# First modulation of a transformer block pair: column tiles by pairs on TensorE, consumed chunk by chunk

### What is the reference?

```python
c_act = jax.nn.silu(c)
mod = (jnp.einsum('bd,dn->bn', c_act, w_ada[l]) + b_ada[l]).reshape(b, N_SUB, 3, D_MODEL)
h = modulate(x, norm_w[l, 0], mod[:, 0, 0], mod[:, 0, 1])   # rms_norm(x, w) * (1 + scale) + shift
x = x + 0.5 * mod[:, 0, 2][:, None, :] * swiglu(h, ffn_w13[l, 0], ffn_w2[l, 0])
```

### What was edited?

All eight tiles go to TensorE, in the order 0, 4, 1, 5, 2, 6, 3, 7, so that a pair p holds 256 columns of shift and the same 256 of scale. Each tile has 8 products with K = 128; the weights are 32 columns (silu of c in one, zeros in the rest), and product k writes to partitions 32*(k % 4) on, so that a bank holds four partial sums. ScalarE copies the bank to GROW, and a product with ones adds up the partials and turns them to columns. Pair 0 is computed before the first strips; pairs 1 to 3 and their turns stand between the chunks of the first strips. VectorE forms MOD, AMOD and the norm for two chunks at a time. x is loaded ahead of c and the tiles; its copies out of the banks alternate between ScalarE and VectorE, and VectorE adds up its squares in place of GpSimd. Three strips are loaded behind the first two tiles, a fourth behind all eight.

```diff
 @sync
+            for i in range(TT):
+                sp.dma_start(XTOK[...], a["x"][...]).then_inc(x_in, 16)
...
+            for n in range(2 * TT):
+                sp.dma_start(first_tile(n).rearrange("p (k n) -> p k n", k=KC), ada(n // 2 + n % 2 * TT)).then_inc(first_in[n], 16)
+                if n == 1:
...
+                    for j in range(LEAD):
+                        load_strip(U_FFN0 + j, j, ...)
+            load_strip(U_FFN0 + LEAD, LEAD, w13[0][:, :, P + FF:2 * P + FF])
 @tensor
-            def modulate(i):
-                pe.wait_ge(pe_gem_in[i], 16)
-                for k in range(KC):
-                    mm = pe.matmul(bank[(6, 7, 5)[i]][0:1, 0:GEM], CSIL[:, C_1 + k:C_1 + k + 1],
-                                   PBUF[:, (i * KC + k) * GEM:(i * KC + k + 1) * GEM], start=k == 0, stop=k == KC - 1)
-                mm.then_inc(pe_gem_done, 1)
+            def modulate(p):
+                for i in range(2):
+                    pe.wait_ge(first_in[2 * p + i], 16)
+                    tile = first_tile(2 * p + i)
+                    for k in range(KC):
+                        g = k % 4
+                        mm = pe.matmul(bank[6 + p % 2][32 * g:32 * g + 32, i * GEM:(i + 1) * GEM], CWIDE[:, 32 * k:32 * k + 32],
+                                       tile[:, k * GEM:(k + 1) * GEM], start=k < 4, stop=k >= 4)
+                    mm.then_inc(gem_done, 1)
+            def turn_modulation(p):
+                pe.wait_ge(grow_ready, p + 1)
+                for i in range(2):
+                    for c in range(2):
+                        at = (p % 2 * 2 + i) * GEM + c * P
+                        mm = pe.matmul(bank[5][:, i * KC + 2 * p + c:i * KC + 2 * p + c + 1], GROW[:, at:at + P], ONES[:, 0:1],
+                                       start=True, stop=True)
+                mm.then_inc(mod_summed, 1)
...
+            pe.wait_ge(cwide_ready, 1)
+            modulate(0)
...
+            stat(warm=0)
+            turn_modulation(0)
+            spread()
             ffn(U_FFN0, [lambda: fold(16, 24, 12),
-                         nothing, lambda: fold(24, 64, 32)], [nothing] * 3)
+                         nothing, lambda: fold(24, 64, 32)], [nothing] * 3,
+                {0: lambda: modulate(1), 1: lambda: turn_modulation(1), 2: lambda: modulate(2),
+                 3: lambda: turn_modulation(2), 4: lambda: modulate(3), 5: lambda: turn_modulation(3)})
 @scalar
+            def first_rows(p):
+                act.wait_ge(gem_done, 2 * p + 2)
+                if p >= 2:
+                    act.wait_ge(mod_summed, p - 1)
+                act.activation(GROW[:, p % 2 * 2 * GEM:(p % 2 + 1) * 2 * GEM], bank[6 + p % 2][:, :], ACT.Copy).then_inc(grow_ready, 1)
...
-            norm(0)
+            norm(0, lambda p: first_rows(p + 1) if p < 3 else None)
 @vector
-            for t in range(5):
-                gem_step(t % GEM_RING, t, C_1, t)
+            for k in range(KC):
+                if k % 2:
+                    dve.wait_ge(x_turned, k + 1)
+                    dve.tensor_copy(chunk(X, k), bank[k % RING][:, :]).then_inc(x_ready[1], 1)
+                if 1 <= k < KC - 1:
+                    dve.wait_ge(sq_ready, k + 1)
+                    lhs = SQ[:, 0:S] if k == 1 else SSUM[:, :]
+                    after(dve.tensor_tensor(SSUM[:, :], lhs, SQ[:, k % 2 * S:(k % 2 + 1) * S], ALU.add))
+                    dve.sem_inc(sq_used, 2 if k == 1 else 1)
...
             token_factors()
             for u in range(LEAD):
                 split_lo(u, u)
-            dve.wait_ge(cols_ready, 2)
-            mod_columns(0, 16, 0)
-            after(factors(A_1, KC, V_NORM))
-            dve.sem_inc(gem_done, 3)
-            norm(A_1, 0)
+            dve.wait_ge(cols_ready, 3)
+            dve.wait_ge(cond_ready, 1)
+            for p in range(4):
+                dve.wait_ge(mod_summed, p + 1)
+                after(dve.tensor_tensor(of_pair(MOD, p), of_pair(bank[5], p), of_pair(COL2, p), ALU.add))
+                after(dve.scalar_tensor_tensor(out=AMOD[...], in0=MOD[...], scalar=1.0, in1=COL1[...], op0=ALU.add, op1=ALU.mult))
...
+                for k in (2 * p, 2 * p + 1):
...
+                    dve.scalar_tensor_tensor(out=chunk(NRM, k % 4), in0=chunk(X, k), scalar=AMOD[:, A_1 + k:A_1 + k + 1],
+                                             in1=bank[4][:, :], op0=ALU.mult, op1=ALU.mult).then_inc(un_ready, 1)
+                for k in (2 * p, 2 * p + 1):
+                    dve.wait_ge(nhi_ready, k + 1)
+                    dve.scalar_tensor_tensor(out=chunk(H_LO, k), in0=chunk(NRM, k % 4), scalar=MOD[:, k:k + 1],
+                                             in1=chunk(H_HI, k).bitcast(F32), op0=ALU.add, op1=ALU.subtract).then_inc(h_ready, 1)
```

More of the change, by code:

```diff
@@ L238, in block_pair_kernel @@
         ROWS3 = sb("ROWS3", [2 * CK2, P], over=where["A_LO"] + 1024)
-        GROW = sb("GROW", [1, 3 * GEM], over=where["A_LO"] + 2048)
+        GROW = sb("GROW", [P, 4 * GEM], over=where["A_LO"] + 2048)
+        CWIDE = sb("CWIDE", [P, KC * 32], over=where["A_LO"] + 6144)
+        PBUF3 = sb("PBUF3", [P, KC * GEM], over=where["A_LO"] + 8192)
         YT = sb("YT", [P, KC * S], over=where["H_HI"])
@@ L256, in block_pair_kernel @@
         gem_done = sem("gem_done")
-        pe_gem_in = [sem(f"pe_gem_in{i}") for i in range(3)]
-        pe_gem_done = sem("pe_gem_done")
+        pe_gem_in = [sem(f"pe_gem_in{i}") for i in range(4)]
+        cwide_zero = sem("cwide_zero")
+        cwide_ready = sem("cwide_ready")
         grow_ready = sem("grow_ready")
@@ L266, in block_pair_kernel @@
         x_turned = sem("x_turned")
-        x_ready = sem("x_ready")
+        x_ready = [sem("x_even_ready"), sem("x_odd_ready")]
         mod_summed = sem("mod_summed")
@@ L386, in strip_of, with first_tile, of_pair @@
             return t[:, slot * STRIP:(slot + 1) * STRIP]
+        def first_tile(n):
+            if n < GEM_RING:
+                return GBUF[:, n * KC * GEM:(n + 1) * KC * GEM]
+            if n < GEM_RING + 3:
+                return PBUF[:, (n - GEM_RING) * KC * GEM:(n - GEM_RING + 1) * KC * GEM]
+            return PBUF3[:, :]
+        first_in = gem_in + pe_gem_in
+        def of_pair(t, p):
+            return t[:, 0:2 * KC].rearrange("p (s k) -> p s k", s=2)[:, :, 2 * p:2 * p + 2]
         def rows_of(w):
@@ L470, in load_ffn @@
                     if u == U_FFN0:
-                        turn(0, LEAD)
+                        turn(0, RING)
                         for it in range(1, chunks // per):
@@ L498, in ada2 @@
                 return ada_2[:, :, bass.ds((t - T_ADA) * GEM, GEM)]
+            for i in range(TT):
+                sp.dma_start(XTOK[:, i * D:(i + 1) * D], a["x"][0, i * P:(i + 1) * P, :]).then_inc(x_in, 16)
             with nc.allow_non_contiguous_dma(reason="1024 numbers, 8 to a partition"):
@@ L504, in _ @@
                     sp.dma_start(CRAW[:, i * KC:(i + 1) * KC], v.rearrange("a (k p) -> p (a k)", p=P)).then_inc(cond_in, 16)
-            for t in range(GEM_RING):
-                load_gem(t, ada(t))
-                if t == 1:
+            for n in range(2 * TT):
+                sp.dma_start(first_tile(n).rearrange("p (k n) -> p k n", k=KC), ada(n // 2 + n % 2 * TT)).then_inc(first_in[n], 16)
+                if n == 1:
                     rows(ROWS1, ["norm_w", "norm1_g_2", "norm2_g_2", "final_norm_g_2", "q_a_norm", "kv_a_norm", "conv_dw_b_2",
@@ L511, in _ @@
                     rows(ROWS3, ["conv_dw_w_2"])
[L512 to L520, removed]
+                    for j in range(LEAD):
+                        load_strip(U_FFN0 + j, j, w13[0][:, :, j // 2 * P + j % 2 * FF:j // 2 * P + j % 2 * FF + P])
+            load_strip(U_FFN0 + LEAD, LEAD, w13[0][:, :, P + FF:2 * P + FF])
             load_ffn(U_FFN0, 0, 8, w13[0], w2[0], ada)
@@ L593, in _ @@
             pool.memset(RPB[:, H * SPAN_IN:], 0.0)
-            pool.memset(SSUM[:, :], 0.0).then_inc(pool_seq, 1)
+            pool.memset(CWIDE[:, :], 0.0).then_inc(cwide_zero, 1)
             pool.wait_ge(pool_seq, 1)
@@ L600, in _ @@
             for i in (2, 3):
-                pool.wait_ge(pool_seq, i + 1)
+                pool.wait_ge(pool_seq, i)
                 pool.tensor_tensor(SUM32[:, :], SUM32[:, :], IDENT[:, 32 * i:32 * i + 32], ALU.add).then_inc(pool_seq, 1)
-            pool.wait_ge(pool_seq, 5)
+            pool.wait_ge(pool_seq, 4)
             pool.sem_inc(const_ready, 1)
             pool.memset(FLIP[:, :], 0.0).then_inc(pool_seq, 1)
-            pool.wait_ge(pool_seq, 6)
+            pool.wait_ge(pool_seq, 5)
             pool.affine_select(out=FLIP[:, :], in_=FLIP[:, :], compare_op=ALU.not_equal, fill=1.0, base=1 - P,
@@ L609, in _ @@
             sq, seq = Tally(sq_ready), Tally(pool_seq)
-            seq.n = 6
+            seq.n = 5
+            sq.n = KC
             def sum_squares(clear):
[L614 to L618, removed]
+                pool.wait_ge(stat_ready, clear)
```

(89 more changed lines are left out.)

### What does the profiler show before the change?

How to read it: one execution, slowest core, us unless ns; L and a number is a source line. 1 busy time by engine, 2 the same in 40 slices (tenths; PEclk the granted TensorE clock), 3 DMA queues, 4 the chain that set the end, 5 groups by cost and what they waited for, 6 DMA issues and landing times.

```text
span 1801.8 us, 23671 instructions
## 1 busy us (share of the span) xinstructions
PE 1766.1 (98%) x8305; PEld 1438.0 (80%) x8305; DVE 1120.8 (62%) x1952; ACT 650.3 (36%) x939; POOL 79.9 (4%) x64
## 2 busy tenths in 40 slices
PE   5999999999999999999999999999999999999998
PEld 3888888888878778887888888988678888888887
DVE  6777678655746655469969953579575363434343
ACT  3542222233255553244222343433354342323232
POOL 2000000020000000200000001200000200000002
PEclk8999999999999999999999999999999999999999
DMA  8766566334223202536656532453300233333331
GB/s 272 234 209 221 160 208 198 114 98 118 75 71 104 59 1 70 171 108 212 203 170 197 166 99 87 117 180 94 59 1 13 82 94 94 94 105 93 93 94 47
DMA packets 361486, 219.98 MB, mean 122 GB/s; under 512 B 11576, under 2 KB 358724, under 8 KB 361412
## 3 DMA queue, kind: packets, MB, share of 16 engines
q1 hardware_dynamic: 361412, 219.03, 40.8%
HBM read 216.91 MB, written 2.11 MB: 122 GB/s over the span
## 4 chain that ended last, share of the span: by engine, by line
PE 94%; DVE 3%; DMA 1%; issue 1%; SPq 1%; ACT 1%; DVEq 0%; ACTq 0%
PE bank L647 26%; PE bank L649 26%; PE bank L648 26%; PE bank L774 3%; PE bank L677 2%; PE bank L678 2%; PE bank L681 1%; PE bank L764 1%; PE bank L832 1%; PE bank L979 1%; DVE GACC L1409 1%; PE bank L980 1%; PE bank L929 1%; PE bank L699 1%; PE bank L809 1%
## 5 line engine op out<-in xcount | busy, mean ns | idle before, releaser
L647 PE MATMUL bank<-H_HI,W_HI 128*128 128x512 f32 x1304 | 508.4, 390 | 1.4 <-DVE W_LO L1385 1.3
L648 PE MATMUL bank<-H_LO,W_HI 128*128 128x512 f32 x1304 | 507.4, 389 | 0.0
L649 PE MATMUL bank<-H_HI,W_LO 128*128 128x512 f32 x1304 | 507.4, 389 | 0.0
L1077 ACT ACTIVATE W_HI<-RAW 128x1024 fp32r<-128x1024 f32 x279 | 293.4, 1055 | 478.9 <-PE bank L649 456.0
L1385 DVE TENSOR_TENSOR W_LO<-RAW,W_HI 128x1024 fp32r<-128x1024 f32 x282 | 345.7, 1226 | 86.5 <-ACT W_HI L1077 76.9
L647 PEld LDWEIGHTS bank<-H_HI,W_HI 128*128 128x128 f32 x1304 | 244.1, 187 | 54.3 <-issue 2.9
L647 PE MATMUL bank<-A_HI,W_HI 128*128 128x512 f32 x736 | 287.0, 390 | 0.0
L649 PE MATMUL bank<-A_HI,W_LO 128*128 128x512 f32 x736 | 286.4, 389 | 0.0
L648 PE MATMUL bank<-A_LO,W_HI 128*128 128x512 f32 x736 | 286.4, 389 | 0.0
L649 PEld LDWEIGHTS bank<-H_HI,W_LO 128*128 128x128 f32 x1304 | 244.1, 187 | 51.5
L648 PEld LDWEIGHTS bank<-H_LO,W_HI 128*128 128x128 f32 x1304 | 244.1, 187 | 51.4 <-issue 0.2
(11 more groups left out here) (266 smaller groups left out, 1679.6 us busy)
## 6 DMA issues: line engine op xcount, KB each, us to landing
RAW<-in_ffn_w SPq DMA_DIRECT2D x120, 512.0 KB, 4.8
GBUF<-in_w_ada SPq DMA_DIRECT2D x33, 1024.0 KB, 6.9
RAW<-in_mlp_w SPq DMA_DIRECT2D x64, 512.0 KB, 3.8
RAW<-in_w_in SPq DMA_DIRECT2D x57, 512.0 KB, 3.8
GBUF<-in_ada_w SPq DMA_DIRECT2D x24, 1024.0 KB, 7.0
RAW<-in_w_out SPq DMA_DIRECT2D x16, 512.0 KB, 3.5
RAW<-in_ffn_w SPq DMA_DIRECT2D x16, 384.0 KB, 3.0
RAW<-in_w_branch SPq DMA_DIRECT2D x8, 512.0 KB, 3.6
```

What stands on the lines that cost most here:

```text
L647: pe.matmul(dst, w_hi, x_hi, start=first and i == 0, stop=False)
L648: pe.matmul(dst, w_hi, x_lo, start=False, stop=False)
L649: mm = pe.matmul(dst, w_lo, x_hi, start=False, stop=last and i == len(blocks) - 1)
L1077: act.activation(strip_of(W_HI, slot), strip_of(RAW, slot), ACT.Copy).then_inc(hi_ready, 1)
```

### How long did it take before?

| what | value |
|---|---|
| time, median of 3 runs | 1803.83 us (1803.43 to 1803.91) |
| the profiled execution | 1803.62 us, its span 1801.8 us |
| busy share of the span: TensorE, VectorE, ScalarE, GpSimd | 98%, 62%, 36%, 4% |
| chain of work that ended last | TensorE 94%, VectorE 3%, DMA 1% |
| x's first transpose on TensorE | starts at 20.48 us |
| VectorE's last sum of a modulation tile | 43.32 us, takes 0.42 us |
| modulation columns (MOD) on VectorE | start at 48.05 us |
| first matmul of the first strips | 50.23 us |
| first matmul of the fourth strip | 66.80 us |

### Did it help?

The kernel needs nearly the same time, 0.38% less.

The changed kernel takes 1797.72 us (median of 6 runs, 1797.28 to 1798.34), the kernel before on the same chip 1804.54 us (6 runs): ratio 0.9962, 95% interval 0.9951 to 0.9972, so 6.8 us less (5.1 to 8.8 by the interval). The profiled execution took 1798.17 us, its span is 1796.4 us.

What follows compares the result with a forecast made beforehand. It took the opening as bound by VectorE's five modulation tiles, ending at 43.7 us. 28.5 + 16.6 + 7.2 + 3 = 55.3 us, plus 0.5 us waiting, put the fourth strip 11 us earlier: 1793 us, range 1788 to 1801.

Steps and rivals of the forecast that it cites:

- The strips were to begin near 28.5 us: Opening, ahead of the first strips: weight splits end near 26.5 us, first modulated chunk takes 2.2 us; strips begin 22 us earlier.
- the second pair, put at nothing in the sum: Later pairs of tiles: two stand inside the strips (7.2 us), the other one before them, with no time added for it.
- Four positions overlap about two at a time, so a pair takes 3.6 us: TensorE's modulation pairs: 7 us one behind another, 3.6 us overlapped; two pairs inside the strips add 7.2 us.
- Three turns of about 1 us: Turns of the later pairs inside the first strips: 0.25 us per instruction, together 3 us in the sum.
- 11 us at the fourth strip carry through to the end: Behind the opening TensorE is busy nearly throughout, so the end moves as much as the fourth strip: 11 us earlier.
- The slower way: Opening: three 7 us pairs on the path, strips start at 33 us, end at 74 us: 1811 us; chance of slower 0.05.

### Why was the prediction right about the side and put the gain too high?

The forecast was 1793 us, 11 us faster; measured were 1797.72 us, 6.8 us faster than before, inside the range of 1788 to 1801. The main cause of the gain is as forecast in kind: the strips no longer wait for all eight modulation tiles, five of them on VectorE; TensorE makes a pair of tiles in 1.9 us at four column positions, and the first strips begin when one pair is there, at 36.10 instead of 50.23 us. The strips then take 23.4 instead of 16.57 us, because pairs and turns stand in them. 7.05 us are left at the fourth strip. Both halves are needed: with all products at one column position the kernel took 1811.26 us, 6.0 us slower than before, and with all four pairs computed ahead of the strips it was only 1.5 us faster than before, its strips beginning at 47.64 us. That x is loaded first, and that GpSimd no longer adds squares while VectorE works, came with the change; their shares in the gain are not shown.

- *The strips were to begin near 28.5 us.* This step failed: they began at 36.10 us, 7.6 us late, and it is the main cause of the miss. The forecast took ScalarE's squares as a sum of durations, the last one ending near 18.5 us; it ended at 23.43 us, 4.9 us late. 1.5 us of that stood at x's first transpose (9.48 us, forecast near 8 us). For the rest, the forecast didn't see that VectorE's program order puts the copy of a later chunk behind the sum of an earlier square, so that squares and copies wait for each other, 3.37 us for two chunks. It also let TensorE work at full clock behind its wait, and the weight splits ended at 32.3 us, by then 5.8 us late. And it left TensorE's queue out: the first chunk was ready near 34.2 us, but the second pair, put at nothing in the sum, stood ahead of it until 36.1 us. Three runs show the first two parts: of the 26.6 us from x's first transpose to the strips, VectorE's copies put ahead of its sums save 1.6 us, the pause filled with dummy products 2.7 us, both together 4.8 us; with both the kernel took 1792.41 us. The second pair's place no run changed.
- *Four positions overlap about two at a time, so a pair takes 3.6 us.* Too long by a factor of nearly two: it takes 1.93 us, and 7.09 us when the same 32 instructions go to one position. So it is nearly four at a time, which gave back 3.3 us in the two pairs inside the strips. That hid nearly half of the first error, by luck: the two have nothing to do with each other. The Trainium skill, "TensorEngine Tiling (Array Packing)", section "Key Properties", says that different tiles can load weights and multiply in parallel. The Trainium skill's table in the section "Theoretical Speedup" of that page gives up to 4 times where the small dimension is at most 32; the trace agrees with 7.09 / 1.93 = 3.7.
- *Three turns of about 1 us.* Slightly too long: 0.79 us each on the chain.
- *11 us at the fourth strip carry through to the end.* They were 7.05 us there, 6.2 us at the last statistics, 5.4 us in the two profiled spans and 6.8 us in the median. So most of it carries through, as forecast.
- *The slower way (positions that don't overlap, 1811 us).* It didn't happen, but it was priced well: the kernel with one position took 1811.26 us, its fourth strip beginning at 73.5 us (forecast 74).

After 4.3 us without a product TensorE was granted a clock of 0.50 (the 1.2 GHz level) from 23.0 to 30.7 us, though it worked there without a gap. With dummy products in the pause it was granted 1.00 (2.4 GHz) up to 25.2 us, and a mean of 0.67 from there to 28 us, again without a gap; the cause of that is open.

### What carries over to other kernels?

When work moves between engines that execute in order, write the new order of each engine down and follow one buffer around the loop: copies that stood behind sums of other chunks cost 1.6 us here, though no instruction in the loop took over 0.7 us. Short products with 32 columns of weights are worth spreading over the four column positions (1.93 instead of 7.09 us here), if the partial sums can be added in a step that exists anyway. Where work is taken off an opening, price the pause it leaves on TensorE too: what followed 4.3 us of it ran at half clock here, and filling it was worth 2.7 us.

### What did the runs show of the hardware?

- 32 instructions of 256 columns with 32 columns of weights took 1.93 us at four positions in turn and 7.09 us at one, at a granted clock of 1.00, although each has the same length in the trace (379 ns). Their 32 weight loads of 0.11 us are 3.5 us together, so loads overlap as well.
- Six sums on VectorE took 8.71 us while GpSimd added squares, and 2.46 us in the other tiles of the same kernel. The two go together in the trace; no run took GpSimd's sums away alone.
- Three loads of 4 KB (c) landed 2.2 to 2.9 us after their issue when they came first, and 6.3 to 6.8 us after it behind x's 2.1 MB. The last one held the issuing queue for 4.5 us, and from 7.5 to 10.5 us the DMA engines moved 42 GB/s, busy for 0.67 of the time. No run tried another order of the loads.
